# Own step orders for TensorE, VectorE and ScalarE in the recurrent layers of a hybrid encoder, one signal per producer, and values with their head mean taken out

### What does this kernel compute?

```python
def rwkv7_mixer(h, w_in, mu, w0, w2, a0, a2, k_k, k_a, r_k, gn_w, gn_b, w_out):
    B, L, D = h.shape
    E, H, N = WIDTH, RWKV_HEADS, RWKV_HEAD_SIZE
    f32 = jnp.float32
    pad = jnp.zeros_like(h[:, :1])
    xx = 0.5 * (jnp.concatenate([pad, h[:, :-1]], axis=1) + jnp.concatenate([h[:, 1:], pad], axis=1)) - h
    mu_cols = jnp.concatenate([jnp.broadcast_to(mu[i][:, None], (D, n)) for i, n in enumerate(RWKV_COLS)], axis=1)
    proj = h @ w_in + xx @ (w_in * mu_cols)
    r, k, v, g, wl, al = jnp.split(proj, RWKV_SPLITS, axis=-1)
    r, k, v = (t.astype(f32) for t in (r, k, v))
    w_raw = w0[:, None, None, :] + jnp.einsum('bldr,dre->dble', jnp.tanh(wl.reshape(B, L, 2, DECAY_LORA)), w2)
    w_log = -jax.nn.softplus(-w_raw.astype(f32)) - 0.5
    decay = jnp.exp(-jnp.exp(w_log))
    a = jax.nn.sigmoid((a0[:, None, None, :] + jnp.einsum('bldr,dre->dble', al.reshape(B, L, 2, ICLR_LORA), a2)).astype(f32))
    kk = (k * k_k).reshape(B, L, H, N)
    kk = (kk / jnp.maximum(jnp.sqrt(jnp.sum(kk * kk, axis=-1, keepdims=True)), 1e-12)).reshape(B, L, E)
    k_d = k[None] * (1.0 + (a - 1.0) * k_a)
    b_d = kk[None] * a

    def time_major(z_f, z_b):
        z = jnp.stack([z_f, jnp.flip(z_b, axis=1)], axis=0).reshape(2, B, L, H, N)
        return jnp.transpose(z, (2, 0, 1, 3, 4))

    xs = (time_major(r, r), time_major(decay[0], decay[1]), time_major(k_d[0], k_d[1]),
          time_major(v, v), time_major(-kk, -kk), time_major(b_d[0], b_d[1]))

    def step(S, inp):
        r_t, w_t, k_t, v_t, a_t, b_t = inp
        sa = jnp.einsum('dbhij,dbhj->dbhi', S, a_t)
        S = S * w_t[..., None, :] + sa[..., None] * b_t[..., None, :] + v_t[..., None] * k_t[..., None, :]
        return S, jnp.einsum('dbhij,dbhj->dbhi', S, r_t)

    S0 = jnp.zeros((2, B, H, N, N), f32)
    _, ys = lax.scan(step, S0, xs)
    y = jnp.transpose(ys[:, 0] + jnp.flip(ys[:, 1], axis=0), (1, 0, 2, 3))
    mean = jnp.mean(y, axis=-1, keepdims=True)
    var = jnp.mean(jnp.square(y - mean), axis=-1, keepdims=True)
    y = ((y - mean) * lax.rsqrt(var + GN_EPS)).reshape(B, L, E) * gn_w + gn_b
    bonus = jnp.einsum('blhn,dblhn,hn->blh', r.reshape(B, L, H, N), k_d.reshape(2, B, L, H, N), r_k.astype(f32))
    y = y + (bonus[..., None] * v.reshape(B, L, H, N)).reshape(B, L, E)
    return (y.astype(h.dtype) * jax.nn.silu(g)) @ w_out
```

### What was edited?

The two common lists become three, one for each engine. A list is walked once per pair as a window; a suffix gives the group, and "+" marks a step of the pair after. So steps of a pair's last group, its k and r products and first steps of the next pair stand among one another, and the inverse of a group stands beside the scan of the group before and the scores of the one after. Shared semaphores are split by producer (`a_ready`, `b_ready`, `rr_ready`, three `mask_ready`, and so on), and each step gets its own waits; several steps are cut in two (`packA0`, `packA1`, `packRa`, `packRb`). The values are transposed with a matrix that takes the mean over the head out of them (identity minus 1/64), so that the outputs have zero mean; the matmuls and the VectorE pass that took the mean from the outputs are gone. The weight loads of a pair are ordered anew to match.

```diff
-GROUP_ORDER = ("rhs0", "z1", "v0", "sa0", "packR", "x0", "v1", "p0", "modA", "KS", "u0", "v2", "rhs1", "y0", "mask0", "x1", "v3", "sa1", "mask1",
-               "u1", "v4", "modB", "p1", "BS", "lora", "x2", "v5", "rhs2", "y1", "mask2", "u2", "v6", "sa2", "decay0", "decay1", "modC", "bt", "x3",
-               "v7", "p2", "modS", "decay2", "u3", "rhs3", "y2", "decay3", "modR", "exp", "x4", "V", "sa3", "rate0", "packA", "u4", "p3", "rate1", "y3",
-               "ab", "L")
...
-HEAD_ORDER = ("q", "rhs0", "bonus", "k0", "sa0", "k1", "lora", "p0", "k2", "decay0", "rhs1", "y0", "k3", "decay1", "sa1", "k4", "p1",
-              "decay2", "decay3", "k5", "rhs2", "y1", "k6", "exp", "sa2", "k7", "p2", "kk", "r0", "r1", "r2", "rhs3", "y2", "sa3", "r3",
-              "y3", "ks", "mean", "r4", "ksb", "msq", "r5", "rate0", "packA", "var", "rate1", "r6", "ab", "L", "spread", "r7", "varb", "norm", "gated")
-EARLY = ("lora", "decay0", "decay1", "decay2", "decay3", "exp", "rate0", "rate1", "packA", "ab", "L")
-V_STEPS = ("v0", "v1", "v2", "v3", "v4", "v5", "v6", "v7", "V")
+PE_ORDER = (
+    "modA.0", "v0", "r7", "v1", "z1.0", "lora.1", "x0.0", "v2", "u0.0", "modB.0", "v3", "x1.0", "BS.0", "u1.0", "KS.0", "x2.0", "v4", "u2.0",
+    "modC.0", "v5", "v6", "v7", "modS.0", "x3.0", "bt.0", "u3.0", "V.0", "x4.0", "ab.1", "u4.0", "rhs0.0", "modA.1", "KS.1", "BS.1", "z1.1",
+    "sa0.0", "lora.2", "modB.1", "x0.1", "p0.0", "y0.0", "u0.1", "rhs1.0", "x1.1", "sa1.0", "u1.1", "p1.0", "x2.1", "rhs2.0", "modC.1", "u2.1",
+    "sa2.0", "y1.0", "p2.0", "bt.1", "rhs3.0", "x3.1", "sa3.0", "y2.0", "u3.1", "y3.0", "x4.1", "modS.1", "p3.0", "u4.1", "ab.2", "rhs0.1",
+    "bt.2", "z1.2", "sa0.1", "BS.2", "x0.2", "KS.2", "u0.2", "p0.1", "x1.2", "y0.1", "rhs1.1", "u1.2", "k0+", "modA.2", "sa1.1", "x2.2",
+    "p1.1", "k1+", "rhs2.1", "u2.2", "y1.1", "sa2.1", "x3.2", "p2.1", "u3.2", "y2.1", "rhs3.1", "x4.2", "sa3.1", "k2+", "modB.2", "u4.2",
+    "rhs0.2", "y3.1", "sa0.2", "lora.0+", "p0.2", "k3+", "k4+", "rhs1.2", "y0.2", "sa1.2", "k5+", "modC.2", "p1.2", "bonus", "rhs2.2", "y1.2",
+    "sa2.2", "k6+", "p2.2", "k7+", "modS.2", "rhs3.2", "y2.2", "sa3.2", "r0+", "y3.2", "ks+", "r1+", "var", "ksb+", "r2+", "r3+", "r4+", "r5+",
+    "varb", "ab.0+", "r6+",)
...
+DVE_ORDER = (
+    "KDS0.0", "x0.0", "LNf.0", "packRa.0", "decay0.1", "x1.0", "decay1.1", "decay2.1", "decay3.1", "x2.0", "mask0.0", "u2.0", "rate0.1",
+    "mask1.0", "rate1.1", "modR.0", "packA0.1", "mask2.0", "x3.0", "packRa.1", "packA1.1", "u3.0", "packRb.1", "x4.0", "L.1", "u4.0",
+    "mask1.1", "mask0.1", "L4.1", "x0.1", "LNf.1", "decay0.2", "x1.1", "decay1.2", "decay2.2", "x2.1", "decay3.2", "u2.1", "rate0.2",
+    "rate1.2", "mask2.1", "x3.1", "packRb.2", "u3.1", "packA1.2", "packA0.2", "x4.1", "modR.1", "packRa.2", "u4.1", "L.2", "y3.0", "L4.2",
...
+ACT_ORDER = (
+    "lora.1", "u0.0", "v3", "u1.0", "modB.0", "exp.1", "u2.0", "modC.0", "v7", "bt.0", "V.0", "u3.0", "modA.1", "rhs0.0", "z1.1", "sa0.0",
+    "lora.2", "modB.1", "p0.0", "u0.1", "rhs1.0", "sa1.0", "u1.1", "p1.0", "rhs2.0", "sa2.0", "u2.1", "modC.1", "p2.0", "exp.2", "rhs3.0",
+    "sa3.0", "u3.1", "bt.1", "p3.0", "rhs0.1", "z1.2", "bt.2", "sa0.1", "u0.2", "p0.1", "rhs1.1", "u1.2", "sa1.1", "modA.2", "p1.1", "rhs2.1",
...
-        def pair_steps(first, last):
-
-            for step in HEAD_ORDER:
-                ahead = step in EARLY or (step[0] in "krv" and step[:3] not in ("rhs", "var"))
-                if ahead and not last:
-                    yield step, True
-                elif not ahead and not first:
-                    yield step, False
+        def steps(order, J, J0, mods):
+
+            for entry in order:
+                name, _, s = entry.rstrip("+").partition(".")
+                N = J + (entry[-1] == "+")
+                if J0 <= N < J0 + KT and (mods or name[:3] != "mod"):
+                    yield name, N, int(s) if s else None
+
+        def scanned(q):
+
+            return q // NSG * 10 + (4, 7, 10)[q % NSG]
+
+        def need(eng, sem_, n):
+            if n > 0:
+                eng.wait_ge(sem_, n)
...
+            if name == "ab":
+                pe.wait_ge(a_ready, q + 1)
+                pe.wait_ge(b_ready, q + 1)
+                need(pe, l_ready, q * 2)
+                need(pe, mask_ready[2], q)
+                if with_mods(layers[0]) and 0 < q <= KT * NSG:
+                    pe.wait_ge(mod_read, q)
+                for d in range(2):
+                    for c in range(GC):
+                        for rows in H2:
+                            mm = pe.matmul(SC[1 - d][rows, c * CH:(c + 1) * CH], AR[rows, p, d, c, 0, :], BK[rows, d, c, 0, :],
+                                           start=True, stop=True)
+                    mm.then_inc(abm_full, 1)
+            if name == "KS":
+                pe.wait_ge(a_ready, q + 1)
+                pe.wait_ge(rr_ready, q + 1)
+                pe.wait_ge(rk_ready, q + 1)
+                for d in range(2):
+                    if s == 0:
+                        pe.wait_ge(lo_tanh, q + 2)
+                    if s == 1:
+                        pe.wait_ge(bt_read, (q - 1) * 2 + d + 1)
+                    if s == 2:
+                        pe.wait_ge(bt_read, q * 2 + d + 1)
...
+            if name == "V":
+                for h in range(2):
+                    pe.wait_ge(v_read[h], J + 1)
+                for c in range(T // CH):
+                    for rows in H2:
+                        mm = pe.matmul((SQB, YB)[c // 6][rows, (c % 6) * CH:(c % 6 + 1) * CH], VB[rows, c * CH:(c + 1) * CH], ID2[rows, 2, :],
+                                       start=True, stop=True)
+                mm.then_inc(vt_full, 1)
...
-            if step[:-1] == "rhs":
+            if name[:-1] == "rhs":
                 if u == 0:
                     if s == 0:
                         pe.wait_ge(vt_read, J + 1)
-                    pe.wait_ge(bt_read, q * 2 + 4)
-                    pe.wait_ge(s_read, q * 3 + 3)
-                    pe.wait_ge(z_ready, q * Z2 + Z2)
-                pe.wait_ge(st_ready, w)
+                    if s == 2:
+                        pe.wait_ge(sa_ready, q * GC)
+                    for d in range(2):
+                        pe.wait_ge(mask_ready[d], q + 1)
+                if state:
+                    pe.wait_ge(st_ready, J * 10 + P_STEPS[s] + u)
...
-                elif step == "mean":
-                    pe.wait_ge(y_all, J + 1)
-                    if mods:
-                        pe.wait_ge(mod_read, J * NSG + NSG)
...
+        def pe_window(pe, J0_, J0, wb, mods):
+
+            for name, J, s in steps(PE_ORDER, J0_, J0, mods):
+                if s is None and name[0] in "krv" and name[1].isdigit():
+                    pe_products(pe, J, J == J0, name, wb)
+                elif name[:3] == "mod":
+                    pe_mod(pe, J, s, name, wb)
+                elif name in ("lora", "ab", "KS", "BS", "bt", "V"):
+                    pe_scores(pe, J, s, name)
+                elif name[0] in "zxu":
+                    pe_inverse(pe, J, s, name)
+                elif s is None:
+                    pe_norms(pe, J, J == J0 + KT - 1, name)
+                elif name != "p3" or s == 0:
+                    pe_chunk(pe, J, s, name)
 
         def pe_mlp(pe, i):
...
-                elif step == "mean":
-                    v.wait_ge(mean_full, J + 1)
-                    for h, b in enumerate(SC):
-                        t = C.mark(v.scalar_tensor_tensor(YA[:, tok(h)], b[:, 0:HALF], -1.0 / HEAD, YA[:, tok(h)], ALU.mult, ALU.add))
-                    C.wait(t)
-                    v.sem_inc(yc_ready, 1)
...
-            if step == "packA":
...
+        def dve_pack(v, C, J, s, name, marks):
+            p, q = s % 2, J * NSG + s
+            if name == "packA0":
                 v.wait_ge(ex_ready, q + 1)
-                v.wait_ge(seq_done, q + (2 if s == 0 else 1))
-                v.wait_ge(bt_full, q * 2 + 2)
-                rate = C.n
-                C.mark(v.scalar_tensor_tensor(AR[:, p, :, :, 0, :], ch4(blocks(KK, s)), -1.0, ch4(EX[:, 2, :, :]), ALU.mult, ALU.mult))
-                C.wait(rate)
-                v.tensor_tensor(BK[:, :, :, 0, :], ch4(AA), ch4(EX[:, 1, :, :]), ALU.mult).then_inc(ab_ready, 1)
-            if step == "packR":
+                need(v, seq_done, q - 1)
+                v.scalar_tensor_tensor(AR[:, p, :, :, 0, :], ch4(blocks(KK, s)), -1.0, ch4(EX[:, 2, :, :]), ALU.mult, ALU.mult).then_inc(a_ready, 1)
+            if name == "packA1":
+                v.wait_ge(ex_ready, q + 1)
+                need(v, abm_full, q * 2)
+                need(v, bs_score, q)
+                need(v, bt_full, q * 2)
+                C.wait(marks["ra"])
+                v.tensor_tensor(BK[:, :, :, 0, :], ch4(AA), ch4(EX[:, 1, :, :]), ALU.mult).then_inc(b_ready, 1)
+            if name == "packRa":
                 if s == 0:
                     for h in range(2):
```

(227 more changed lines are left out.)

583 lines of the change are left out of this document (220 added, 363 removed), and 6 rows, old and new, of tables (ACT_ORDER, DVE_ORDER).

### What did one profiled run look like?

How to read it: one execution, slowest core, us unless ns; L and a number is a source line. 1 busy time by engine, 2 the same in 40 slices (tenths; PEclk the granted TensorE clock), 3 DMA queues, 4 the chain that set the end, 5 groups by cost and what they waited for, 6 DMA issues and landing times. The chain is left out here.

```text
span 3828.5 us, 93888 instructions
## 1 busy us (share of the span) xinstructions
PE 3369.4 (88%) x41284; PEld 2426.7 (63%) x41284; DVE 2094.1 (55%) x4085; ACT 1155.9 (30%) x2840; POOL 0.2 (0%) x4
## 2 busy tenths in 40 slices
PE   5999899888889799999988999499998899889978
PEld 4566776776776656666655555355667766776665
DVE  1454554554455336778762699625555655565442
ACT  3123343333333233333320210212233333333330
POOL 0000000000000000000000000000000000000000
PEclk8999999999999899999998999599999999999989
DMA  4111211111121131011002111031100000000003
GB/s 174 55 47 47 70 35 47 59 44 44 53 70 32 68 108 47 31 34 50 28 28 92 47 50 55 8 102 34 35 15 15 15 20 13 15 15 20 24 14 109
DMA packets 65667, 178.91 MB, mean 47 GB/s; under 512 B 9088, under 2 KB 22400, under 8 KB 65280
## 3 DMA queue, kind: packets, MB, share of 16 engines
q1 hardware_dynamic: 53328, 143.95, 11.4%
q10 hardware_dynamic: 11952, 29.10, 2.0%
HBM read 157.30 MB, written 15.73 MB: 45 GB/s over the span
## 5 line engine op out<-in xcount | busy, mean ns | idle before, releaser
L1722 DVE SCALAR_TENSOR_TENSOR RBF<-bank,ID 128x256 bf16<-128x256 f32 x480 | 192.7, 421 | 396.6 <-PE bank L636 389.9
L979 PE MATMUL bank<-BY,W 128*128 128x384 f32 x1024 | 346.4, 498 | 39.8 <-DVEq L1788 27.1
L843 PE MATMUL bank<-BH,W 128*128 128x384 f32 x1024 | 342.5, 489 | 3.9 <-ACT HX L1279 3.3
L979 PEld LDWEIGHTS bank<-BY,W 128*128 128x128 f32 x1024 | 197.1, 195 | 174.7 <-DVEq L1788 28.2
L843 PEld LDWEIGHTS bank<-BH,W 128*128 128x128 f32 x1024 | 191.4, 191 | 134.4 <-issue 14.0
L1080 PE MATMUL bank<-BH,W 128*128 128x384 f32 x768 | 250.4, 487 | 0.3 <-ACT BH L1431 0.3
L979 PE MATMUL bank<-BZ,W 128*128 128x384 f32 x640 | 213.4, 497 | 16.9 <-DVE BZ L2051 16.9
L1768 DVE SCALAR_TENSOR_TENSOR CACC<-CU,CV,CACC 128x798 f32<-128x798 f32 x232 | 224.1, 1040 | 0.0
L1080 PEld LDWEIGHTS bank<-BH,W 128*128 128x128 f32 x768 | 145.6, 190 | 104.6 <-ACT BH L1431 3.5
L796 PE MATMUL bank<-BD,W 128*128 128x384 f32 x512 | 199.0, 511 | 12.5 <-DVEq L1584 12.5
L755 PE MATMUL bank<-BH,W 128*128 128x384 f32 x512 | 206.8, 533 | 1.2 <-ACTq L1452 1.2
(11 more groups left out here) (294 smaller groups left out, 6355.3 us busy)
## 6 DMA issues: line engine op xcount, KB each, us to landing
W<-in_mod_w SPq DMA_DIRECT2D x96, 512.0 KB, 3.5
W<-in_rw_w_in SPq DMA_DIRECT2D x68, 512.0 KB, 3.5
W<-in_hy_w_in SPq DMA_DIRECT2D x32, 512.0 KB, 3.7
x_scratch<-BX ACTq DMA_DIRECT2D x32, 384.0 KB, 3.9
W<-in_cf_w_in SPq DMA_DIRECT2D x24, 512.0 KB, 3.3
W<-in_rw_w_out SPq DMA_DIRECT2D x16, 512.0 KB, 3.8
W<-in_hy_w_out SPq DMA_DIRECT2D x8, 512.0 KB, 3.6
W<-in_cf_w_out SPq DMA_DIRECT2D x8, 512.0 KB, 3.8
```

The source lines that it names most:

```text
L843: mm = pe.matmul(pj(h), W[:, s, k, :], BH[:, k, tok(h)], start=(k == 0), stop=(k == KT - 1))
L979: mm = pe.matmul(pj(h), lhs(k), rhs(k, h), start=(k == 0), stop=(k == nk - 1))
L1722: v.scalar_tensor_tensor(RBF[:, d, :, :], xout(d), -1.0, bc(ID2[:, 1 if r < NBF else 0, :], GC), ALU.mult, ALU.add).then_inc(ir_ready, 1)
```

### What were the times without the change?

| | |
|---|---|
| time, median of 3 runs | 3824.39 us (3821.23 to 3828.82) |
| profiled execution | 3830.26 us, span 3828.5 us |
| TensorE busy | 3369.4 us, 88% of the span |
| VectorE busy | 2094.1 us, 55% |
| ScalarE busy | 1155.9 us, 30% |
| mean granted TensorE clock | 0.94 |

### Did it help?

The edit saved 9.6% of the run time.

The changed kernel takes 3459.36 us (median of 4 runs, 3458.17 to 3460.31) against 3825.61 us before (3821.23 to 3828.82): 366 us less, a ratio of 0.9036 (95% interval 0.9019 to 0.9053).

The account below looks back on a forecast made before the run. The prediction took TensorE to bound the recurrent pairs. It counted 113 us of idle time, 22 us of the mean and 36 us of clock, 170 us in all, giving 3655 us, between 3565 and 3760.

Parts of the forecast that it names:

- waits of order: Recurrent pairs: TensorE's idle time comes from step sequence, not throughput, since VectorE has over 100 us of slack in 250.
- these three gaps: TensorE idle in 750 us: 21.1 before the scores, 19.8 before the first inverse step, 12.6 before the bonus.
- the discount on the idle time: Recurrent pairs: only 55% (113 us) of some 205 us of TensorE idle time was counted as recovered.
- The strongest way to the other side: Three fixed lists block one another; a pair's idle time grows from 13 to 18 us, about 3880 us; slower 0.10.
- the clock that returns behind the gaps: TensorE's mean granted clock is 0.95; at most 5% of 1,790 busy us, some 90 us, 40% counted (36 us).
- the 224 busy us in 250: TensorE's busy time in both recurrent layers, against VectorE's 132 to 139 us and ScalarE's 92 us.
- The mean: Mean matmuls on TensorE go: 9.2 us for six pairs, about 25 us for 16, most of it counted (22 us).
- The ceiling of the prediction: Largest possible gain, 320 us: idle time 205, mean matmuls 25 and clock 90.

### Why the direction was right and the size was not

**The main cause is the order.** Sixteen pairs of heads, eight in each of the two recurrent layers, went from 130.1 to 107.1 us each. The prediction said that TensorE bounds these pairs and stands idle where a step comes up before its operand does, that these are waits of order, and that the new lists would fill them. That is what happened. With the split signals and the zero-mean values kept and the old sequence put back in all three lists, the kernel took 3816 us instead of 3459, with the gaps as large as ever: 20.7 us in 750 before the a-b scores (the matmuls of the packed operands AR and BK; the prediction called them the k scores), 22.0 before the first matmuls of the triangular inverse and 12.4 before the bonus. With the new order these three gaps are zero. That run also waited 29.5 us for weights whose loads had kept the new order, 4.5 us in the kernel before. So some 330 to 357 of the 366 us need the new order. What the order does without split signals was not tried.

**The step that failed is the discount on the idle time.** The prediction counted 55% of the 205 us in which TensorE stood idle, 113 us, and left the rest to new waits, to the ends of the layers and to the recurrence's own latency. No row spoke for such a remainder. Measured, TensorE's idle time fell from 13.6 to 1.2 us a pair, 12.4 x 16 = 198 us: 97% of the term. The strongest way to the other side, three lists blocking one another head-on, did not happen in this kernel. On a small scale it was one exchange of neighbours away: with the mean's matmuls and subtraction put back so that VectorE did the subtraction and ScalarE the squares behind it ahead of the next pair's key norm, TensorE waited some 2.9 us in 14 of the 16 pairs, and exchanging the two steps gave 59 us.

**The clock and the rest of the busy time were sized too small.** For the clock that returns behind the gaps the prediction counted 36 us, 40% of at most 90. Busy time fell by 10.7 us a pair, 171 us, of which the matmuls of the mean explain 9.2 / 6 = 1.5 us a pair. The kernel before ran three stretches of each pair at the lower of TensorE's two levels, 1.2 instead of 2.4 GHz; these are the ones of one pair of the last layer, and above them the four gaps behind which they begin (start, length, what, idle before it):

```profile
3011.50 1.95 PE L577 MATMUL bank<-BK,AR 64*64 64x64 f32 x32 [1.98 <-DVE BK L1690]
3038.33 1.15 PE L577 MATMUL bank<-BK,AR 64*64 64x64 f32 x32 [1.54 <-DVE BK L1690]
3041.59 0.31 PE L606 MATMUL bank<-ID2B,RBF 64*64 64x64 bf16 x8 [1.64 <-DVE RBF L1706]
3065.02 1.82 PE L732 MATMUL bank<-SQ,K 128*128 128x384 f32 x4 [2.07 <-DVE SQ L1543]
```

```profile
3011.56:3018.39 6.83, 6.15 (x108) 5.82 (x110) 6.40 (x15) 1.79 (x6) 0.00 (x0) 0.50 0.01 2
3042.28:3045.69 3.41, 3.31 (x64) 3.31 (x66) 3.19 (x8) 1.11 (x5) 0.00 (x0) 0.50 0.00 0
3066.17:3069.58 3.41, 3.41 (x10) 1.43 (x10) 1.42 (x5) 0.00 (x0) 0.00 (x0) 0.50 0.02 5
```

They hold 12.9 us of work, which at the upper level would take at least half as long; the clock is thus worth at most 6.4 us a pair, 103 us. After the change no stretch of the ten pairs falls below 1.00. Filling the old gaps with idle matmuls brought the clock back to 0.98 to 1.00 without the new order. It took 5.5 us a pair off the busy time (idle matmuls not counted), but only 42 to 44 us off the kernel, for the old waits took the rest. So the clock's share of the 171 us is an estimated 5.5 x 16 = 88 us, and at most 103. Another 59 us or so, at least 2.8 us a pair, went away that neither the clock nor the mean explains, and its cause stays open. Part of the 224 busy us in 250 that the prediction started from may have been waiting too, counted as busy because a matmul's end in the profile is modelled; no run isolates this. The Trainium skill says of these ends in "Perfetto Trace Analysis", under "Tensor Engine Instruction (MATMUL, LD_WEIGHTS)", that they are estimates and not observations; no run here shows the true ends.

**The mean was sized by its matmuls, and its worth depends on the order.** The prediction counted 22 of the 25 us that its matmuls take. With the old order kept, the zero-mean values and the split signals together took 1.8 us off a pair of the last layer, about this price; the whole kernel gained only 10 us, with some 25 us more of waiting for weights in the first layer. In the new order, with hardly a wait left, putting the mean back cost 35 us, and 94 us where it held up a step of the next pair. So the price of the matmuls was sound where nothing else moved, and it left out that one long step in a poor place holds up others.

**The sum.** From the ten pairs measured, idle time 198 + mean 1.5 x 16 = 24 + the rest of the busy time 9.2 x 16 = 147 make 369 us; 366 were measured. The ceiling of the prediction, 205 + 25 + 90 = 320 us, came nearer than the forecast, and was itself too low, because the busy time held more than the mean and the clock.

### What carries over to other kernels?

Where one engine is the bound and its idle time repeats at few places, list each gap with what ended it; if independent work for that engine lies further down the list, start from the whole gap as recoverable (97% of it came back here) and take off only what a row speaks for. Add the slow-clock stretches behind the gaps, at half their length at most. In engines that take their steps in order, a step that must wait long belongs behind every step that others are waiting for: look at what the producer did just before it, for the wait that the trace names may belong to a step that stands ahead of it and that it does not need. The Trainium skill gives the search in "Perfetto Trace Analysis", "Optimization Strategy": find the gaps on the bounding engine and the semaphore that each waits for; this case's trace agrees, with three places that held 53.5 of some 78 us of idle time in 750.
